# Another order of the SBUF tensors in a two-block transformer kernel

## Chip, cores and metric

The kernel runs on one core of a Trainium2 chip. The metric is device time in microseconds; three runs of the kernel are shown, and their median is taken. All inputs lie in HBM at the start and the output ends there.

## The reference

Two transformer blocks run one after the other on 256 tokens of 1024 features, in float32.

```python
# first block, DEPTH = 2 layers
xn = rms_norm(x, norm_mix[i])
y = moba_attention(...) if i % 3 == 0 else pool_mixer(...)   # layer 0: attention, layer 1: pooling
x = x + y
x = x + squared_relu_mlp(rms_norm(x, norm_mlp[i]), w_up, w_down)   # 1024 -> 4096 -> 1024
# second block, one layer
u = rms_norm_2(h, norm_mix)
z, xbc, dt_raw, q_a, c_kv, k_rope, gate_ssd, gate_mla = split_cols(u @ w_in, IN_SPLITS)
h = h + (sigmoid(gate_ssd) * (ssd_branch(...) @ w_ssd_out) + sigmoid(gate_mla) * (mla_branch(...) @ w_mla_out)) @ w_o
h = h + memory_cross_attention(rms_norm_2(h, ...), rms_norm_2(mem, ...), w_xq, w_xkv, w_xo)
h = h + hierarchical_moe(rms_norm_2(h, ...), ...)     # 32 experts, 2 for each token
return rms_norm_2(h, norm_final)
```

## The kernel before

All the large products up to the experts are **split matmuls**. A float32 operand is written as the sum of two float32r parts, high and low, and a product is made of three matmuls: high x high, high x low, low x high (lines 911 to 913, in `three`). The weights come from HBM in chunks of 1 MB into the four slots of `ring`. ScalarE makes the high part of half a chunk (line 1557) and VectorE the low part (line 2112); both go into `weights_parts`, which has four units of 1024 columns for the high and four for the low parts. TensorE then multiplies a half chunk, 24 or 48 matmuls of 128 x 128 weights with 256 columns each. `xnorm_parts` holds the parts of the normalised rows, `hidden_parts` the parts of the feed-forward layers' hidden values, and `expert_cols` the parts of the first-layer and memory rows: the inputs of both feed-forward layers' first products, of the first three chunks of the second block, of the merged branches and of the memory's keys and values. In most products the weights are the stationary operand and the rows stream past; where values are wanted token by token (`project_split_natural`, the pool mixer), the rows are stationary and `weights_parts` streams.

The order of the work is written out: a plan fixes the order of the chunks, and each engine has its own queue of instructions with semaphore waits. The two feed-forward layers alternate 48 matmuls of the first product (`up`, rows from `expert_cols`) and 48 of the second (`down`, rows from `hidden_parts`), in the loop of `mlp`.

The experts at the end aren't split. Their weights are loaded into pieces of `arena`, `ring` and `expert_raw` in turn (five buffers), and plain float32 matmuls (lines 1487 and 1516) have 32 or 64 token rows as the stationary operand and the weights as the moving one.

The tensors in SBUF are allocated one after the other by `nc.sbuf_tensor`, each at the next multiple of 32 bytes in every partition, from byte 16,512 on. Two tensors can share a place: one is opened and closed at once, and the next one then starts at the same byte.

```python
def three(out, lh, ll, rh, rl, start, stop, **more):
    pe.matmul(out, lh, rh, start=start, stop=False, **more)
    pe.matmul(out, lh, rl, start=False, stop=False, **more)
    return pe.matmul(out, ll, rh, start=False, stop=stop, **more)
```

## Time and profile before

| | |
|---|---|
| runs shown | 1291.67, 1296.78, 1296.94 us; median 1296.78 |
| profiled execution | 1293.73 us, its span 1291.9 us |
| TensorE matmul, busy | 1224.4 us, 95% of the span, 10751 instructions |
| TensorE weight load, busy | 1087.1 us, 84% |
| VectorE, ScalarE, GpSimd, busy | 775.8 us (60%), 629.3 us (49%), 89.1 us (7%) |
| granted TensorE clock | 0.988 of full on the mean |
| DMA | 270.67 MB, 210 GB/s on the mean |

The span runs from the first to the last of the program's instructions in one profiled execution; the execution's own time has 1.8 us around it. Busy time counts an engine's own instructions. Matmuls overlap each other in the engine, so one matmul's duration is longer than the time from its start to the next start.

### The profile page before, as it was taken

Reading aid. Unit: us, or ns where it says so; the run is one execution under the profiler, and the core shown is the slowest. Engines: PE = TensorE matmul, PEld = TensorE weight load, DVE = VectorE, ACT = ScalarE, POOL = GpSimd, SP = SyncE. Lnnn points to the kernel's source line nnn. Section 1 sums busy time; section 2 is a strip of 40 time slices with the busy share of each in tenths; the row PEclk is TensorE's granted clock in tenths of the full one; section 3 lists DMA queues with packets and bytes.
Section 4 is the critical chain, followed back from the end, with each engine's and each line's share of the span. In section 5 each row is a group of like instructions: output and inputs, shape, how many; then the busy total and the mean of one; then the engine's idle time right before and its main releaser. Section 6 shows DMA issues by size and latency. Waiting matters only on the chain.

```text
span 1291.9 us, 26132 instructions
## 1 busy us (share of the span) xinstructions
PE 1224.4 (95%) x10751; PEld 1087.1 (84%) x10751; DVE 775.8 (60%) x1302; ACT 629.3 (49%) x1075; POOL 89.1 (7%) x93
## 2 busy tenths in 40 slices
PE   7999999999999999999999989999999999999862
PEld 7999999999999999999999978899999655555441
DVE  6676655566755566899899888777654621111102
ACT  6565544454644454676656576655543322222112
POOL 0000100000100000000000120011000021212113
PEclk9999999999999999999999999999999999999996
DMA  8653555554455554555453473355543598999994
GB/s 281 202 164 131 172 187 194 179 181 157 138 196 189 177 187 123 167 161 182 151 158 102 140 255 100 117 178 184 175 131 113 226 415 357 384 416 415 414 415 169
DMA packets 149411, 270.67 MB, mean 210 GB/s; under 512 B 11693, under 2 KB 120370, under 8 KB 139326
## 3 DMA queue, kind: packets, MB, share of 16 engines
q1 hardware_dynamic: 143104, 260.72, 57.4%
q0 software_dynamic: 5840, 8.41, 2.1%
q8 instruction: 73, 1.20, 0.4%
q14 instruction: 28, 0.23, 0.1%
q10 hardware_dynamic: 366, 0.12, 0.0%
HBM read 265.01 MB, written 13.11 MB: 215 GB/s over the span
## 4 chain that ended last, share of the span: by engine, by line
PE 78%; DVE 10%; DMA 5%; issue 3%; ACT 2%; SPq 2%; POOL 0%; DVEq 0%; POOLq 0%; ACTq 0%
PE psum L911 19%; PE psum L912 18%; PE psum L913 18%; PE psum L1487 9%; PE psum L1516 4%; DVE weights_parts L2112 2%; DMA arena<-in_w_exp_up 2%; DVE arena L2502 2%; DMA expert_raw<-in_w_exp_up 2%; SPq L817 1%; ACT weights_parts L1557 1%; PE psum L1315 1%; PE psum L1501 1%; PE psum L1438 1%; PE psum L960 1%
## 5 line engine op out<-in xcount | busy, mean ns | idle before, releaser
L2112 DVE TENSOR_TENSOR weights_parts<-ring,weights_parts 128x1024 fp32r<-128x1024 f32 (+3 forms) x312 | 363.3, 1184 | 160.3 <-ACT weights_parts L1557 160.0
L1557 ACT ACTIVATE weights_parts<-ring 128x1024 fp32r<-128x1024 f32 (+3 forms) x312 | 308.8, 1009 | 174.8 <-PE psum L913 174.3
L911 PE MATMUL psum<-xnorm_parts,weights_parts 128*128 128x256 f32 x884 | 255.5, 289 | 5.8 <-DVE xnorm_parts L2261 2.0
L912 PE MATMUL psum<-xnorm_parts,weights_parts 128*128 128x256 f32 x884 | 249.0, 282 | 0.0
L913 PE MATMUL psum<-xnorm_parts,weights_parts 128*128 128x256 f32 x884 | 248.9, 282 | 0.0
L911 PE MATMUL psum<-expert_cols,weights_parts 128*128 128x256 f32 (+1 forms) x688 | 194.4, 283 | 3.3 <-DVE expert_cols L2130 2.1
L912 PE MATMUL psum<-expert_cols,weights_parts 128*128 128x256 f32 (+1 forms) x688 | 192.0, 279 | 0.0
L913 PE MATMUL psum<-expert_cols,weights_parts 128*128 128x256 f32 (+1 forms) x688 | 192.0, 279 | 0.0
L911 PE MATMUL psum<-hidden_parts,weights_parts 128*128 128x256 f32 x640 | 181.3, 283 | 2.7 <-DVE hidden_parts L2570 1.7
L912 PE MATMUL psum<-hidden_parts,weights_parts 128*128 128x256 f32 x640 | 179.8, 281 | 0.0
L913 PE MATMUL psum<-hidden_parts,weights_parts 128*128 128x256 f32 x640 | 179.6, 281 | 0.0
L911 PEld LDWEIGHTS psum<-xnorm_parts,weights_parts 128*128 128x128 f32 x884 | 167.3, 189 | 10.8 <-issue 4.8
L912 PEld LDWEIGHTS psum<-xnorm_parts,weights_parts 128*128 128x128 f32 x884 | 167.3, 189 | 1.1 <-issue 1.0
L913 PEld LDWEIGHTS psum<-xnorm_parts,weights_parts 128*128 128x128 f32 x884 | 167.3, 189 | 0.0
L911 PEld LDWEIGHTS psum<-expert_cols,weights_parts 128*128 128x128 f32 (+1 forms) x688 | 128.7, 187 | 5.0 <-DVE expert_cols L2130 2.3
L912 PEld LDWEIGHTS psum<-expert_cols,weights_parts 128*128 128x128 f32 (+1 forms) x688 | 128.8, 187 | 0.4
L913 PEld LDWEIGHTS psum<-expert_cols,weights_parts 128*128 128x128 f32 (+1 forms) x688 | 128.7, 187 | 0.1
L911 PEld LDWEIGHTS psum<-hidden_parts,weights_parts 128*128 128x128 f32 x640 | 120.5, 188 | 3.5 <-issue 3.5
L912 PEld LDWEIGHTS psum<-hidden_parts,weights_parts 128*128 128x128 f32 x640 | 120.6, 188 | 0.0
L913 PEld LDWEIGHTS psum<-hidden_parts,weights_parts 128*128 128x128 f32 x640 | 120.6, 188 | 0.0
L1487 PE MATMUL psum<-arena 128*64 128x256 f32 (+1 forms) x928 | 76.0, 345 | 10.8 <-DMA arena<-in_w_exp_up 10.8
L1487 PEld LDWEIGHTS psum<-arena 128*64 128x64 f32 (+1 forms) x928 | 45.9, 129 | 38.0 <-DMA arena<-in_w_exp_up 12.6
(416 smaller groups left out, 1731.8 us busy)
## 6 DMA issues: line engine op xcount, KB each, us to landing
ring<-in_mlp_w_up SPq DMA_DIRECT2D x32, 1024.0 KB, 5.4
ring<-in_mlp_w_down SPq DMA_DIRECT2D x32, 1024.0 KB, 4.9
ring<-in_w_in SPq DMA_DIRECT2D x30, 1024.0 KB, 5.4
arena<-in_w_exp_down SPq DMA_DIRECT2D x20, 1024.0 KB, 19.3
arena<-in_w_exp_gate SPq DMA_DIRECT2D x14, 1024.0 KB, 18.0
arena<-in_w_exp_up SPq DMA_DIRECT2D x14, 1024.0 KB, 21.2
ring<-in_attn_w_qkv SPq DMA_DIRECT2D x12, 1024.0 KB, 8.2
ring<-in_w_exp_gate SPq DMA_DIRECT2D x12, 1024.0 KB, 12.6
```

The lines of the kernel that those rows point to most:

```text
L817: sp.dma_start(dst, w[e].rearrange("o p n -> p (o n)")).then_inc(pair_in[buf], 16)
L911: pe.matmul(out, lh, rh, start=start, stop=False, **more)
L912: pe.matmul(out, lh, rl, start=False, stop=False, **more)
L913: return pe.matmul(out, ll, rh, start=False, stop=stop, **more)
L960: mm = pe.transpose(bank(b)[:, dst:dst + P], PROB[at][:, n % at.bufs, src:src + P], ident)
L1315: pe.matmul(o[:, 0:TOK], vh[:, 0, h * VH:(h + 1) * VH], pt[:, 0:TOK], start=True, stop=False, skip_group_check=True)
L1438: return pe.matmul(bank((4 + k) % 8), part, sort[:, tb, :], start=first, stop=last, skip_group_check=True)
L1487: mm = pe.matmul(bank(4 + n % 2)[p0:p0 + b.size, 0:width], x_cols[:, k, :], src, start=(k == 0), stop=(k == KT - 1), skip_group_check=True)
L1516: mm = pe.matmul(bank(n % Y_KEPT)[p0:p0 + b.size, 0:width], acts[:, n % 2, k * b.size:(k + 1) * b.size], raw[buf][2][:, k * D + i * width: ...
L1557: ins = act.activation(high, src, ACT.Copy)
L2112: ins = dve.tensor_tensor(low, src, high.bitcast(F32), ALU.subtract)
L2502: ins = dve.scalar_tensor_tensor(acc[:, sh:], u[:, 0:TOK - sh], col("conv_w_2", tap * (XBC // P) + t), acc[:, sh:], ALU.mult, ALU.add)
```

## The change

The statements that allocate the SBUF tensors stand in another order. No tensor changes its size, its name, its type or its contents, and no instruction is added, removed or moved. `dtn`, `unit_pair`, `std_col`, `smax`, `ssum` and `srec` now come first, then `weights_parts` (shared with `expert_raw`), `dskip`, `xnorm_parts` (shared with `rows_back`), `gain_both` and `place_ids`, `hidden_parts` (shared with `hidden_raw`), `dskip_all`, `arena` (shared with `arena_low`, `expert_cols` and `arena_high`), and then `ring`, `consts` and the rest in their former order. Start bytes of a partition, before and after, worked out from the sizes:

| tensor | before | modulo 512 | after | modulo 512 |
|---|---|---|---|---|
| weights_parts, expert_raw | 52512 | 288 | 17408 | 0 |
| xnorm_parts, rows_back | 96768 | 0 | 50240 | 64 |
| hidden_parts, hidden_raw | 113152 | 0 | 66688 | 128 |
| arena | 145728 | 320 | 75008 | 256 |
| expert_cols | 194880 | 320 | 124160 | 256 |
| ring | 16512 | 128 | 158464 | 256 |

```diff
--- before.py
+++ after.py
@@ -405,53 +405,53 @@
         def sem(name):
             return ctx.enter_context(nc.semaphore(name))
 
-        ring = sb("ring", [P, SLOTS, SLOT])
-        consts = sb("consts_sb", [P, C_N])
+        dtn = sb("dtn", [P, 5, SH])
+        unit_pair = sb("unit_pair", [2 * SH, SH], F32R)
+        std_col = sb("std_col", [P, 2, TB])
+        smax = sb("smax", [P, 3, 2])
+        ssum = sb("ssum", [P, 3, 2])
+        srec = sb("srec", [P, 3, 2])
         with nc.sbuf_tensor("weights_parts", [P, 2 * UNITS * UNIT], F32R) as w_parts:
             pass
         w_raw = sb("expert_raw", [P, 2 * UNITS * UNIT])
-        cols = sb("cols", [P, 2 * P])
         dskip = sb("dskip", [P, ZT])
-        dskip_all = sb("dskip_all", [P, SH])
-        ssd_par = sb("ssd_par", [SH, 4])
-        sin_t = sb("sin_t", [P, TOK])
-        cos_t = sb("cos_t", [P, TOK])
-        x = sb("xres", [P, KT, TOK])
         with nc.sbuf_tensor("xnorm_parts", [P, 2 * KT * TOK], F32R) as x_parts:
             pass
         rows_back = sb("rows_back", [P, 2 * KT * TOK])
+        gain_both = sb("gain_both", [P, KT])
+        place_ids = sb("place_ids", [P, 8], I32)
         with nc.sbuf_tensor("hidden_parts", [P, 4 * 512], F32R) as hid_parts:
             pass
         hid_raw = sb("hidden_raw", [P, 4 * 512])
-        sq = sb("squares", [P, KT, TOK])
-        cb_sb = sb("cb_sb", [P, TOK])
-        std = sb("std", [P, 3, TOK])
-        std_col = sb("std_col", [P, 2, TB])
-        gain_both = sb("gain_both", [P, KT])
-        smax = sb("smax", [P, 3, 2])
-        ssum = sb("ssum", [P, 3, 2])
-        srec = sb("srec", [P, 3, 2])
-        rope_a = sb("rope_a", [P, 2, TOK])
-        rope_b = sb("rope_b", [P, 2, TOK])
-        kpe = sb("kpe", [P, TOK])
-        dta = sb("dta", [SH, 2, TOK])
-        acum_parts = sb("acum_parts", [2 * SH, TOK], F32R)
-        unit_pair = sb("unit_pair", [2 * SH, SH], F32R)
-        dtn = sb("dtn", [P, 5, SH])
-        router_w = sb("router_w", [P, KT, EG + NE])
-        router_b = sb("router_b", [P, EG + NE])
-        zeros = sb("zeros", [P, 512], BF16)
-        eps_col = sb("eps_col", [P, 3])
-        place_ids = sb("place_ids", [P, 8], I32)
-        slot_rows = sb("slot_rows", [P, NB], I32)
-        window_ids = sb("window_ids", [1, NB], I32)
-        expert_ids = sb("expert_ids", [1, NB], I32)
+        dskip_all = sb("dskip_all", [P, SH])
         with nc.sbuf_tensor("arena", [P, ARENA], F32) as arena:
             pass
         sb("arena_low", [P, M_COLS])
         with nc.sbuf_tensor("expert_cols", [P, M_END - M_COLS], F32R) as moe_cols:
             pass
         sb("arena_high", [P, ARENA - M_COLS])
+        ring = sb("ring", [P, SLOTS, SLOT])
+        consts = sb("consts_sb", [P, C_N])
+        cols = sb("cols", [P, 2 * P])
+        ssd_par = sb("ssd_par", [SH, 4])
+        sin_t = sb("sin_t", [P, TOK])
+        cos_t = sb("cos_t", [P, TOK])
+        x = sb("xres", [P, KT, TOK])
+        sq = sb("squares", [P, KT, TOK])
+        cb_sb = sb("cb_sb", [P, TOK])
+        std = sb("std", [P, 3, TOK])
+        rope_a = sb("rope_a", [P, 2, TOK])
+        rope_b = sb("rope_b", [P, 2, TOK])
+        kpe = sb("kpe", [P, TOK])
+        dta = sb("dta", [SH, 2, TOK])
+        acum_parts = sb("acum_parts", [2 * SH, TOK], F32R)
+        router_w = sb("router_w", [P, KT, EG + NE])
+        router_b = sb("router_b", [P, EG + NE])
+        zeros = sb("zeros", [P, 512], BF16)
+        eps_col = sb("eps_col", [P, 3])
+        slot_rows = sb("slot_rows", [P, NB], I32)
+        window_ids = sb("window_ids", [1, NB], I32)
+        expert_ids = sb("expert_ids", [1, NB], I32)
         psum = ctx.enter_context(nc.psum_tensor("psum", [P, 8, 512], F32))
         ytab = nc.dram_tensor("result_rows", (2 * TOK, D), F32, kind="Internal").ap()
 
```

## Rows read from the trace of the kernel before

**Rows 1.** Chain that ended last, by line.
```profile
by line: PE psum L911 18.9%; PE psum L912 18.4%; PE psum L913 18.4%; PE psum L1487 8.8%; PE psum L1516 3.9%; issue 2.7%; DVE weights_parts L2112 2.5%; DMA arena<-in_w_exp_up 1.8%; DVE arena L2502 1.8%; DMA expert_raw<-in_w_exp_up 1.8%; SPq 
```

**Rows 2.** Stretches: us, busy us by engine, granted clock, DMA share, GB/s.
```profile
core 0: us, PE busy (x) PEld busy (x) DVE busy (x) ACT busy (x) POOL busy (x), PEclk, DMA share, GB/s
126.46:310.00 183.54, 182.40 (x1544) 181.53 (x1542) 108.10 (x107) 89.87 (x108) 6.17 (x3) 1.00 0.56 186
...
610.00:746.00 136.00, 135.44 (x1174) 129.61 (x1174) 122.91 (x263) 80.97 (x144) 5.74 (x11) 1.00 0.47 144
...
761.00:842.00 81.00, 76.89 (x557) 67.48 (x558) 63.15 (x131) 50.42 (x129) 0.73 (x1) 1.00 0.39 134
...
1022.00:1270.00 248.00, 229.86 (x2676) 128.62 (x2679) 45.60 (x121) 52.85 (x142) 46.38 (x48) 0.97 0.98 397
```

**Rows 3.** Costliest groups by line: count | busy us, mean ns | idle before.
```profile
L2112 DVE TENSOR_TENSOR weights_parts<-ring,weights_parts 128x1024 fp32r<-128x1024 f32 (+3 forms) x312 | 363.3, 1184 | 160.3 <-ACT weights_parts L1557 160.0
L911 PE MATMUL psum<-xnorm_parts,weights_parts 128*128 128x256 f32 x884 | 255.5, 289 | 5.8 <-DVE xnorm_parts L2261 2.0 <-issue 2.0 <-DVE arena L2502 1.7
...
L911 PE MATMUL psum<-expert_cols,weights_parts 128*128 128x256 f32 (+1 forms) x688 | 194.4, 283 | 3.3 <-DVE expert_cols L2130 2.1 <-DVE expert_cols L2125 1.3
...
L911 PE MATMUL psum<-hidden_parts,weights_parts 128*128 128x256 f32 x640 | 181.3, 283 | 2.7 <-DVE hidden_parts L2570 1.7 <-DVE hidden_parts L2370 1.0
...
L911 PE MATMUL psum<-weights_parts,xnorm_parts 128*128 128x256 f32 x96 | 27.8, 290 | 1.4 <-DVE xnorm_parts L2130 0.8 <-issue 0.5
...
L911 PE MATMUL psum<-weights_parts,expert_cols 128*128 128x256 f32 x64 | 18.1, 282 | 0.0
```

**Rows 4.** Matmuls in time, first feed-forward loop: start us, duration us.
```profile
207.18 0.28 PE L911 MATMUL psum<-hidden_parts,weights_parts 128*128 128x256 f32 x1
...
212.86 0.28 PE L911 MATMUL psum<-expert_cols,weights_parts 128*128 128x256 f32 x1
...
218.46 0.28 PE L911 MATMUL psum<-hidden_parts,weights_parts 128*128 128x256 f32 x1
```

**Rows 5.** Matmuls in time, first projection: 42 starts apart.
```profile
46.96 0.28 PE L911 MATMUL psum<-xnorm_parts,weights_parts 128*128 128x256 f32 x1
...
51.93 0.28 PE L911 MATMUL psum<-xnorm_parts,weights_parts 128*128 128x256 f32 x1
```

**Rows 6.** Matmuls in time, values of the first attention: 42 starts apart.
```profile
77.34 0.28 PE L911 MATMUL psum<-weights_parts,xnorm_parts 128*128 128x256 f32 x1
...
82.25 0.28 PE L911 MATMUL psum<-weights_parts,xnorm_parts 128*128 128x256 f32 x1
```

**Rows 7.** Matmuls in time, values of the memory attention: 42 starts apart.
```profile
933.72 0.28 PE L911 MATMUL psum<-weights_parts,expert_cols 128*128 128x256 f32 x1
...
938.69 0.28 PE L911 MATMUL psum<-weights_parts,expert_cols 128*128 128x256 f32 x1
```

**Rows 8.** Weight loads in time, one-column matmuls of the pool stage.
```profile
311.42 0.19 PEld L913 LDWEIGHTS psum<-weights_parts,xnorm_parts 128*128 128x128 f32 x1
311.54 0.97 PEld L1108 LDWEIGHTS psum<-consts_sb,arena 128*128 128x128 f32 x8
```

**Rows 9.** VectorE, 128x512 with two inputs, by line.
```profile
L2366 DVE SCALAR_TENSOR_TENSOR arena<-psum,arena 128x512 f32<-128x512 f32 x32 | 22.1, 689 | 29.0 <-ACT arena L1751 29.0
L2175 DVE TENSOR_TENSOR xres<-psum,xres 128x512 f32<-128x512 f32 x12 | 8.3, 689 | 18.0 <-PE psum L913 18.0
L2546 DVE TENSOR_TENSOR arena<-rope_a,arena 128x512 f32<-128x512 f32 x8 | 5.5, 692 | 0.3
```

**Rows 10.** Groups of 126 to 310 us, the splits.
```profile
L2112 DVE TENSOR_TENSOR weights_parts<-ring,weights_parts 128x1024 fp32r<-128x1024 f32 x64 | 80.2, 1254 | 58.8 <-ACT weights_parts L1557 58.7
...
L1557 ACT ACTIVATE weights_parts<-ring 128x1024 fp32r<-128x1024 f32 x64 | 67.6, 1057 | 61.6 <-PE psum L913 61.6
```

**Rows 11.** Groups of 1022 to 1270 us, plain float32 matmuls of one form.
```profile
L1487 PE MATMUL psum<-arena 128*64 128x256 f32 x480 | 59.2, 390 | 4.4 <-DMA arena<-in_w_exp_up 4.4
L1487 PE MATMUL psum<-ring,arena 128*64 128x256 f32 x256 | 38.6, 384 | 1.0 <-DMA ring<-in_w_exp_up 1.0
...
L1487 PE MATMUL psum<-expert_raw,arena 128*64 128x256 f32 x192 | 31.0, 384 | 1.1 <-DMA expert_raw<-in_w_exp_up 1.1
```

**Rows 12.** Three stretches of the expert stage, columns as in rows 2.
```profile
1046.20:1062.20 16.00, 16.00 (x212) 8.96 (x202) 3.02 (x8) 3.47 (x11) 3.84 (x4) 1.00 1.02 416
1062.20:1070.20 8.00, 8.00 (x108) 4.62 (x106) 1.41 (x3) 2.12 (x5) 1.50 (x2) 1.00 1.01 412
1070.20:1083.40 13.20, 13.20 (x118) 6.77 (x111) 2.81 (x6) 2.90 (x8) 2.38 (x3) 1.00 1.02 413
```


## Prediction

> **What bounds the kernel now.** I read the page first, then stretches of the run, then single matmul starts. The page says that TensorE is busy for 95% of the span, and of the chain that ended last 18.9 + 18.4 + 18.4 = 55.7% is the three split matmuls of lines 911, 912 and 913: 0.557 x 1291.9 = 720 us [rows 1]. By stretch [rows 2] the program has two parts. Up to 976 us TensorE is nearly always busy, at full granted clock, while DMA carries 0.3 to 0.7 of what it can. From 1022 to 1270 us (the experts) DMA is at 0.98 and moves 397 GB/s; that part is held by transfers as much as by TensorE.
>
> The split matmuls are what an address could touch. Their groups are 884, 688, 640, 96 and 64 instructions on each of the three lines [rows 3], 2372 x 3 = 7116 in all. A matmul's own duration in a trace (279 to 289 ns) overlaps its neighbours; what counts is the time from one start to the next. I take it from starts that lie many matmuls apart in a stretch without waits.
> - rows of hidden_parts streaming past weights_parts: (212.86 - 207.18) us / 48 = 118.3 ns [rows 4]
> - expert_cols streaming past weights_parts: (218.46 - 212.86) / 48 = 116.7 ns [rows 4]; both kinds alternate in the same loop, under the same load on the other engines
> - xnorm_parts past weights_parts: (51.93 - 46.96) / 42 = 118.3 ns [rows 5]
> - weights_parts past xnorm_parts: (82.25 - 77.34) / 42 = 116.9 ns [rows 6]
> - weights_parts past expert_cols: (938.69 - 933.72) / 42 = 118.3 ns [rows 7]
>
> So there are two rates, 116.8 and 118.3, and neither the moving tile nor the stationary one alone decides which: weights_parts as the moving operand has both. The start addresses do sort them. A tensor starts at the next multiple of 32 bytes after the one before, from byte 16,512 of a partition, so before the change weights_parts lies at 288 modulo 512, xnorm_parts and hidden_parts at 0, expert_cols at 320. Moving start minus stationary start, modulo 256, is 224 for each of the three slow pairs and 32 for both fast ones. Nearly every step inside these tensors is a multiple of 512 bytes and changes nothing in that.
>
> **How much could be had.** The nearest floor in this trace is a run of matmuls with the same 128-column 4-byte weight load but one moving column: eight loads in 0.97 us, the last of them lasting 0.19, so (0.97 - 0.19) / 7 = 111.4 ns per load [rows 8]. A matmul that reads new weights each time won't go below that. The mean now is (4764 x 118.3 + 2352 x 116.8) / 7116 = 117.8 ns, 4764 being the matmuls of the slow pairs (2652 + 1920 + 192). So 6.4 ns of each matmul is excess over the load alone, and 1.5 ns is what two placements already differ by.
>
> Not all of 7116 x 117.8 ns = 838 us counts. The chain holds 720 us of it, a share of 0.86. The rest lies where other work paces: from 610 to 746 us VectorE is busy for 122.9 of 136 us, and from 761 to 842 us TensorE is idle for 4.1 us and only in part on these matmuls [rows 2]. So 1 ns per matmul is 7116 x 0.86 = 6.1 us of the end.
>
> **The change part by part.** No instruction is added or removed; only addresses move.
> 1. Split matmuls. By the same count of sizes the new starts are 0 (weights_parts), 64 (xnorm_parts), 128 (hidden_parts), 256 (expert_cols) modulo 512. The differences become 64 for xnorm_parts, 128 for hidden_parts, 256 for expert_cols, and 448 and 256 with the roles turned. None of them was seen before: the trace has only odd multiples of 32, and after the change all are multiples of 64. Bounds: below, all come to the load's 111.4 ns, a gain of 6.4 x 6.1 = 39 us. Above, the excess over the load could double for every pair, a loss of 39 us; nothing excludes it, but the seen spread of 1.5 ns makes it far. The nearest rows are the seen ones: all pairs at the fast one, 116.8, gives 1.0 x 6.1 = 6 us. I take a little more, 116.0 ns, one seventh of the way from there to the floor, because the new differences are aligned to 64 bytes and because each pair now has a difference away from 224. That is 1.8 x 6.1 = 11 us gained. This step is a choice, not a derivation.
> 2. The splits that make the weights: ScalarE at line 1557 and VectorE at line 2112 read ring and write weights_parts, whose starts go from 128 and 288 to 256 and 0. VectorE operations of one shape (128x512, two inputs) on three different sets of tensors last 689, 689 and 692 ns [rows 9], so placement is worth under 1% there. In the first feed-forward stretch VectorE idles 58.8 us and ScalarE 61.6 us waiting [rows 10], so nothing of it reaches the end. If that cover were gone, 1% of the 363 us of line 2112 [rows 3] would cost 3.6 us. I cost it at 0.
> 3. The plain float32 matmuls of the experts read windows in arena and weights in arena, ring and expert_raw, at differences of 0, 64 and 224 modulo 256 now. The same form lasts 390, 384 and 384 ns [rows 11]. They leave no sign of a placement effect above 6 ns in 384, and the stage is held by DMA. Cost 0; half of that sign over the 248 us of the stage would be 2 us either way.
> 4. Transfers. They land in ring at 128 modulo 256, in arena at 64 and in expert_raw at 32, and afterwards all three at 0. In three stretches of the expert stage, in which mostly arena, ring and expert_raw are filled in turn, DMA moved 416, 412 and 413 GB/s [rows 12]. I see no dependence; 1% of 248 us would be 2.5 us. Cost 0.
> Sum: -11 us. The profiled execution had a span of 1291.9 us and 1293.7 us as its time; that is 3.0 us, 0.2%, under the median of the three runs, 1296.8, so the sum goes on either. I put it on the median: 1296.8 - 11 = 1286 us, 0.85% faster.
>
> **A rule against this change.** The two kinds of split matmul take 118.3 and 116.7 ns in one loop [rows 4]. The Trainium skill, page "SBUF — State Buffer", section "Who interferes with whom", gives TensorE two independent read ports, one for the moving operand and one for weight loads, and says that it never waits on anyone; the 16-byte line of its section "Specifications (TRN2)" is met by every start here either way. By that rule the whole change is worth 0 and the time stays at 1296.8. The trace disagrees with it by 1.5 ns a matmul, but with no more than that.
>
> For the transfers, what the trace shows is rows 12. The Trainium skill, page "DMA: Bandwidth & Descriptors", section "How a descriptor splits into AXI transactions", says that a transfer that starts off a 256-byte boundary pays for the bytes below its start; an estimate from it is 4 beats in 256 at the worst, 1.6%, some 4 us of the expert stage. The trace shows no such difference between ring at 128 and expert_raw at 32.
>
> **Rivals.**
> A. *Placement evens out.* The new differences cost as the old ones do on average. By distance from the seen values (32 fast, 224 slow, modulo 256), 64 is nearer the fast one, 128 and 256 are as near to one as to the other. Then xnorm_parts gains 1.5 ns x 2652, hidden_parts 0.75 x 1920, and expert_cols loses 0.75 x 2064: 4.0 + 1.4 - 1.5 = 3.9 us, times 0.86 is 3 us: 1293 us. For it: the effect seen so far is small. The rule of the Trainium skill above would give this outcome too, at 1296.8. Against it: the floor is 6 ns away, and something holds the matmuls off it.
> B. *A collision instead of a relief (slower).* Differences of a whole number of 64-byte lines may put the weight load and the moving stream into the same part of the memory at every step, where now they are half a line apart. Place: the split matmuls, above all expert_cols at 256, where the streams start alike modulo 256. Price: at 119.8 ns for all pairs, as far above the slow rate as the fast one lies below it, a loss of 2.0 x 6.1 = 12 us, 1309 us. It decides above 118.9 ns mean, where the loss passes 6.5 us. For it: all pairs leave the values for which a rate is known. Against it: plain float32 matmuls at difference 0 show nothing [rows 11].
> C. *Most of the excess goes.* All pairs come near 112 to 113.5 ns: 4.3 to 5.8 x 6.1 = 26 to 35 us, 1262 to 1271 us. For it: the load floor of rows 8. Against it: no pair seen shows a mean under 116.7.
>
> **How the numbers follow.** This kernel's measurement tells about 0.5% (6.5 us) from no change. Forecast (mean between 113.6 and 116.7, 1271 to 1290 us): 0.33. A, no change (1290 to 1303): 0.37. B (above 1303): 0.16. C (below 1271): 0.14. The two faster cases hold 0.47, more than A, and the forecast is the likelier of them, so I name 1286. For the sign: faster 0.47, same 0.37, slower 0.16. For a range that holds 8 times in 10 I leave out 0.06 of C, below 1263, and 0.14 of B, above 1304: 1263 to 1304. The forecast's own range is 1271 to 1290.
>
> **What the profile would show.** Right: in the loop of the first feed-forward stage, 48 matmuls of hidden_parts and of expert_cols each take 5.57 us or less where they took 5.68 and 5.60; the instruction counts, the clock and DMA's 412 to 416 GB/s in the expert stage are the same; the stretch from 126 to 310 us is about 1536 x (117.5 - 116.0) = 2.3 us shorter. Step 1 is wrong if these means are at 5.64 or more (A), or above 5.71 (B); steps 2 to 4 are wrong if line 2112 changes by more than 1% or the expert stage by more than 3 us. The share 0.86 is wrong if the end moves by clearly less than the matmuls' means say, with VectorE's line 2112 in the chain instead.

## The result, and the profile after

The changed kernel takes 1299.9 us (median of 17 runs, 1296.5 to 1301.2), the kernel before 1294.9 us beside it (17 runs, 1291.7 to 1297.9). The ratio is 1.0033, with a 95% interval of 1.0024 to 1.0041. It is a little slower, under the 0.5% that I had set as the bound of "same", and on the other side of no change than the 1286 us forecast. The forecast was put on the median of three runs of the kernel before, 1296.8 us; over 17 runs that median is 1294.9. The time lies inside the range of 1263 to 1304.

The page of the changed kernel gives the same instruction counts on every engine; its span is 6.0 us longer (part 1 of the page: busy us, share of the span, instructions; part 4: chain by line).

```profile
span 1297.9 us, 26132 instructions
...
PE 1232.0 (95%) x10751; PEld 1094.7 (84%) x10751; DVE 775.7 (60%) x1302; ACT 629.0 (48%) x1075; POOL 90.3 (7%) x93
...
PE psum L911 19%; PE psum L912 18%; PE psum L913 18%; PE psum L1487 10%; PE psum L1516 5%; DVE weights_parts L2112 2%; DVE arena L2502 2%; DMA arena<-in_w_exp_up 2%; ACT weights_parts L1557 1%; PE psum L1501 1%; PE psum L1315 1%; SPq L817 1%; PE psum L1438 1%; PE psum L960 1%; PE psum L1368 1%
```

TensorE is busy for 7.6 us more, VectorE and ScalarE for the same time. The matmuls in time, first feed-forward loop, as in [rows 4] (start us, duration us):

```profile
207.51 0.28 PE L911 MATMUL psum<-hidden_parts,weights_parts 128*128 128x256 f32 x1
...
213.22 0.28 PE L911 MATMUL psum<-expert_cols,weights_parts 128*128 128x256 f32 x1
...
218.97 0.28 PE L911 MATMUL psum<-hidden_parts,weights_parts 128*128 128x256 f32 x1
```

48 matmuls with rows from hidden_parts take 213.22 - 207.51 = 5.71 us, 119.0 ns each; 48 with rows from expert_cols take 218.97 - 213.22 = 5.75 us, 119.8 ns each. Before, it was 118.3 and 116.7. The fast kind of the loop has become the slow one, and it is now slower than anything seen before. The first projection, 45 starts apart this time, as in [rows 5]:

```profile
47.07 0.28 PE L911 MATMUL psum<-xnorm_parts,weights_parts 128*128 128x256 f32 x1
...
52.37 0.28 PE L911 MATMUL psum<-xnorm_parts,weights_parts 128*128 128x256 f32 x1
```

(52.37 - 47.07) / 45 = 117.8 ns, where it was 118.3. The table gives the mean time from start to start over all matmuls of a pair whose next start follows without a wait, with the count on the three lines, the difference of the two starts modulo 256 bytes, and what the whole pair costs more.

| moving past stationary | count | difference | before | difference | after | in all |
|---|---|---|---|---|---|---|
| xnorm_parts past weights_parts | 2652 | 224 | 118.3 | 64 | 117.6 | -2.0 us |
| hidden_parts past weights_parts | 1920 | 224 | 118.3 | 128 | 118.8 | +0.9 us |
| expert_cols past weights_parts | 2064 | 32 | 116.8 | 0 | 119.8 | +6.2 us |
| weights_parts past xnorm_parts | 288 | 32 | 117.0 | 192 | 115.3 | -0.5 us |
| weights_parts past expert_cols | 192 | 224 | 118.2 | 0 | 119.8 | +0.3 us |

The sum is +4.9 us. In the trace, each feed-forward layer is 2.3 us longer (132.88 to 310.17 us before, 132.29 to 311.88 after; 333.47 to 510.33 and 336.90 to 516.00), and the sort of the tokens by expert (line 1438), which follows the last split matmul, begins at 1021.9 us, where it began at 1015.2: 6.7 us later. That is more than the table gives. Between the two layers, in the pool stage, the granted clock fell in this execution, and not in the one before. A second execution of the same changed kernel (the run "changed, again" below) had the full clock there. Before, changed, changed again:

```profile
314.00:328.00 14.00, 12.38 (x93) 11.71 (x92) 10.68 (x24) 8.38 (x19) 0.00 (x0) 1.00 0.23 76
314.00:328.00 14.00, 12.53 (x85) 11.87 (x85) 9.01 (x19) 7.38 (x15) 0.00 (x0) 0.88 0.23 76
314.00:328.00 14.00, 12.53 (x97) 12.08 (x97) 10.64 (x22) 8.30 (x17) 0.00 (x0) 1.00 0.22 76
```

All three executions have the same 10751 matmuls in the same order, so one and the same matmul can be compared. The table gives by how much the changed kernel falls behind (us) from one matmul to another, the stretches named by their times in the kernel before, beside what the pairs' rates give for the matmuls of the stretch:

| stretch before | changed | changed, again | by the rates |
|---|---|---|---|
| start to 126 | -0.7 | -0.2 | -0.7 |
| 126 to 310, first layer | +2.4 | +2.4 | +2.7 |
| 310 to 335, pool stage | +1.7 | +0.1 | +0.1 |
| 335 to 515, second layer | +2.2 | +2.3 | +2.6 |
| 515 to the sort | +1.0 | +1.1 | +0.5 |

So 1.7 us of the 6.7 are the clock of this one execution. The other 5.0, and the 5.6 of the second execution, go with the placement. After the sort, little is given back: the span is 6.0 us longer; the medians of the 17 runs differ by 5.0. By stretch, columns as in [rows 2]:

```profile
126.46:310.00 183.54, 183.22 (x1530) 182.55 (x1530) 105.96 (x104) 88.31 (x104) 6.16 (x3) 1.00 0.55 181
...
610.00:746.00 136.00, 135.76 (x1183) 129.92 (x1182) 123.54 (x260) 80.38 (x140) 2.87 (x5) 1.00 0.45 138
...
761.00:842.00 81.00, 76.83 (x550) 68.00 (x549) 64.87 (x130) 51.68 (x128) 0.66 (x2) 0.98 0.41 142
...
1022.00:1270.00 248.00, 232.94 (x2616) 132.88 (x2616) 51.15 (x134) 54.81 (x144) 42.91 (x44) 0.97 0.98 404
```

The first stretch holds 1530 matmuls in the same 183.54 us, where it held 1544. The granted clock of 0.98 from 761 to 842 us cost nothing there: the same matmuls take 0.1 us more than in the kernel before. In the last stretch, DMA's share is still 0.98, but it moves 404 GB/s and not 397, although the experts began 6.7 us later. In 60 us in which both kernels do nothing but expert work, before and then after:

```profile
1190.00:1250.00 60.00, 49.43 (x621) 26.80 (x617) 7.82 (x22) 11.22 (x31) 9.71 (x10) 0.94 1.02 415
```

```profile
1190.00:1250.00 60.00, 52.70 (x691) 29.48 (x693) 8.54 (x22) 12.15 (x34) 11.21 (x12) 0.96 1.02 422
```

The same share of DMA, 1.02, now carries 422 GB/s for 415. From the sort to the last store of a result row it is 258.3 us before and 256.0 after. But from that store to the end of the span it is 18.4 us before and 20.0 after (one of the four instructions that gather result rows lasts 2.04 us, where it lasted 0.99), and 20.6 in the second execution; why is open. So two things moved with the placement: the split matmuls lost 5.0 to 5.6 us, and the transfers of the experts gave 2.3 us back by the last store, of which 0.7 reached the end in this pair of executions.

### The profile page after: what moved, and what is told of

Its sections match the earlier page's. It is cut to its first block, busy times and chain, and to the rows that moved or that the text cites. A ratio compares the mean times of both kernels' runs of the same rounds, so it can differ in the third digit from the quotient of the medians.

```text
span 1297.9 us, 26132 instructions
## 1 busy us (share of the span) xinstructions
PE 1232.0 (95%) x10751; PEld 1094.7 (84%) x10751; DVE 775.7 (60%) x1302; ACT 629.0 (48%) x1075; POOL 90.3 (7%) x93
## 4 chain that ended last, share of the span: by engine, by line
PE 80%; DVE 10%; DMA 3%; issue 3%; ACT 3%; SPq 1%; POOL 0%; DVEq 0%; POOLq 0%; ACTq 0%
PE psum L911 19%; PE psum L912 18%; PE psum L913 18%; PE psum L1487 10%; PE psum L1516 5%; DVE weights_parts L2112 2%; DVE arena L2502 2%; DMA arena<-in_w_exp_up 2%; ACT weights_parts L1557 1%; PE psum L1501 1%; PE psum L1315 1%; SPq L817 1%; PE psum L1438 1%; PE psum L960 1%; PE psum L1368 1%
## 5 line engine op out<-in xcount | busy, mean ns | idle before, releaser
L2112 DVE TENSOR_TENSOR weights_parts<-ring,weights_parts 128x1024 fp32r<-128x1024 f32 (+3 forms) x312 | 363.2, 1184 | 163.7 <-ACT weights_parts L1557 163.4
L1557 ACT ACTIVATE weights_parts<-ring 128x1024 fp32r<-128x1024 f32 (+3 forms) x312 | 308.7, 1009 | 177.5 <-PE psum L913 177.2
L911 PE MATMUL psum<-expert_cols,weights_parts 128*128 128x256 f32 (+1 forms) x688 | 196.7, 286 | 3.3 <-DVE expert_cols L2130 2.0
L913 PE MATMUL psum<-expert_cols,weights_parts 128*128 128x256 f32 (+1 forms) x688 | 194.6, 283 | 0.0
L912 PE MATMUL psum<-expert_cols,weights_parts 128*128 128x256 f32 (+1 forms) x688 | 194.6, 283 | 0.0
L911 PEld LDWEIGHTS psum<-expert_cols,weights_parts 128*128 128x128 f32 (+1 forms) x688 | 131.2, 191 | 4.9 <-DVE expert_cols L2130 2.2
L912 PEld LDWEIGHTS psum<-expert_cols,weights_parts 128*128 128x128 f32 (+1 forms) x688 | 131.2, 191 | 0.4
L913 PEld LDWEIGHTS psum<-expert_cols,weights_parts 128*128 128x128 f32 (+1 forms) x688 | 131.2, 191 | 0.1
```

The source lines that it names most:

```text
L1557: ins = act.activation(high, src, ACT.Copy)
L2112: ins = dve.tensor_tensor(low, src, high.bitcast(F32), ALU.subtract)
```

## The experiments

After the result I held theory D: the rate of a split matmul hangs on the difference of the two start addresses modulo 256, and on nothing else of the placement. Its rival P: it hangs on each tensor's own place. Theory T is of the transfers: into starts at multiples of 256 bytes they are faster. Each kernel below is the changed kernel with only the order of allocation changed, unless said otherwise, and each diff is against the changed kernel. Means are taken as in the table above; W, X, H, A stand for the starts of weights_parts, xnorm_parts, hidden_parts, and arena with expert_cols, modulo 512.

### The loss alone undone: expert_cols moved, with arena and ring

W 0, X 64, H 128, A and ring 288.

```diff
         hid_raw = sb("hidden_raw", [P, 4 * 512])
-        dskip_all = sb("dskip_all", [P, SH])
+        router_b = sb("router_b", [P, EG + NE])
         with nc.sbuf_tensor("arena", [P, ARENA], F32) as arena:
...
         consts = sb("consts_sb", [P, C_N])
+        dskip_all = sb("dskip_all", [P, SH])
         cols = sb("cols", [P, 2 * P])
...
         router_w = sb("router_w", [P, KT, EG + NE])
-        router_b = sb("router_b", [P, EG + NE])
         zeros = sb("zeros", [P, 512], BF16)
```

> The changed kernel with arena, and expert_cols in it, 32 bytes further on (288 modulo 512, difference to the weights 32 modulo 256), xnorm_parts and hidden_parts as in the changed kernel. Theory D: expert_cols goes from 119.8 back to 116.8 ns, xnorm_parts and hidden_parts stay at 117.8 and 118.8; 2064 x 3.0 ns = 6.2 us less, less what the transfers lose: 1294 to 1296 us. Rival P says the same of xnorm_parts and hidden_parts but nothing of expert_cols. Rival W, the loss of the changed kernel comes from elsewhere than expert_cols: 1300 us.

Measured: 1293.6 us, ratio to before 0.9995 (0.9984 to 1.0005). expert_cols is back at 117.1 ns, hidden_parts stays at 118.7, xnorm_parts at 117.3. One loop, first feed-forward layer:

```profile
212.45 0.28 PE L911 MATMUL psum<-expert_cols,weights_parts 128*128 128x256 f32 x1
...
218.10 0.28 PE L911 MATMUL psum<-hidden_parts,weights_parts 128*128 128x256 f32 x1
```

This one is at 5.65 / 48 = 117.7 ns, others at 116.8: at one and the same placement there are two rates, each held over whole chunks. The sort begins at 1014.6 us, where it began at 1021.9 and 1020.8 in the two executions of the changed kernel. The move of arena, with expert_cols in it, and of ring by 32 bytes takes the whole loss away; of the rates with weights_parts stationary, that of expert_cols alone changed by more than 0.3 ns.

### All rows at difference 32

W 0, and X, H, A and ring at 32.

```diff
         w_raw = sb("expert_raw", [P, 2 * UNITS * UNIT])
-        dskip = sb("dskip", [P, ZT])
+        gain_both = sb("gain_both", [P, KT])
         with nc.sbuf_tensor("xnorm_parts", [P, 2 * KT * TOK], F32R) as x_parts:
...
         rows_back = sb("rows_back", [P, 2 * KT * TOK])
-        gain_both = sb("gain_both", [P, KT])
-        place_ids = sb("place_ids", [P, 8], I32)
         with nc.sbuf_tensor("hidden_parts", [P, 4 * 512], F32R) as hid_parts:
...
         hid_raw = sb("hidden_raw", [P, 4 * 512])
-        dskip_all = sb("dskip_all", [P, SH])
         with nc.sbuf_tensor("arena", [P, ARENA], F32) as arena:
...
         consts = sb("consts_sb", [P, C_N])
+        dskip = sb("dskip", [P, ZT])
+        place_ids = sb("place_ids", [P, 8], I32)
+        dskip_all = sb("dskip_all", [P, SH])
         cols = sb("cols", [P, 2 * P])
```

> Order of the tensors only: weights_parts at 0, xnorm_parts, hidden_parts and expert_cols all at 32 modulo 512 (moving start minus stationary start is 32 wherever the weights stand still, 224 modulo 256 where they stream). Theory D, the rate of a split matmul hangs on that difference modulo 256 alone: the three main pairs at 116.8 ns, the two pairs in which the weights stream at 118.3; 4572 matmuls gain 1.5 ns over the kernel before, times 0.86 = 6 us, so 1289 us against 1295. Rival P, it hangs on each tensor's own place: hidden_parts and xnorm_parts need not share a rate, and nothing says 116.8; the time stays within 3 us of before. Theory T, transfers into starts at a multiple of 256 bytes are faster in the expert stage: ring and arena are at 32 here, so DMA stays at 415 GB/s there and not at 423.

Measured: 1291.5 us, ratio 0.9977 (0.9966 to 0.9989). The means are 116.8 (xnorm_parts), 117.0 (hidden_parts) and 117.0 (expert_cols). hidden_parts, which had never been seen below 118.2, now shows the fast rate:

```profile
281.06 0.28 PE L911 MATMUL psum<-expert_cols,weights_parts 128*128 128x256 f32 x1
...
286.66 0.28 PE L911 MATMUL psum<-hidden_parts,weights_parts 128*128 128x256 f32 x1
```

5.60 / 48 = 116.7 ns here, for expert_cols; hidden_parts has the same in the 48 that follow (286.66 to 292.26 us). Of the 6 us that were expected, only half is there (3 us). In part that is because some stretches sit at 117.8: with the measured means the pairs give 5.7 us, 4.9 after the share of 0.86. The profiled execution, in which the sort begins 1.6 us earlier than before, shows another part: its granted clock is 0.88 from 314 to 328 us, as in the changed kernel, and the same matmuls lose 1.6 us there. How many of the other runs had it is not known. In the expert stage, ring and arena at 32 and expert_raw at 0 modulo 256 let DMA move 418 GB/s from 1190 to 1250 us, and not the 415 expected.

### The same differences at other places

Three kernels keep the differences 64, 128, 256 of the change and shift everything: by 64 (W 64, X 128, H 192, A and ring 320), by 32 and by 128 modulo 256. A fourth is the changed kernel once more.

Shifted by 64:

```diff
         srec = sb("srec", [P, 3, 2])
+        dskip = sb("dskip", [P, ZT])
         with nc.sbuf_tensor("weights_parts", [P, 2 * UNITS * UNIT], F32R) as w_parts:
...
         w_raw = sb("expert_raw", [P, 2 * UNITS * UNIT])
-        dskip = sb("dskip", [P, ZT])
+        gain_both = sb("gain_both", [P, KT])
+        place_ids = sb("place_ids", [P, 8], I32)
         with nc.sbuf_tensor("xnorm_parts", [P, 2 * KT * TOK], F32R) as x_parts:
...
         rows_back = sb("rows_back", [P, 2 * KT * TOK])
-        gain_both = sb("gain_both", [P, KT])
-        place_ids = sb("place_ids", [P, 8], I32)
+        eps_col = sb("eps_col", [P, 3])
+        ssd_par = sb("ssd_par", [SH, 4])
         with nc.sbuf_tensor("hidden_parts", [P, 4 * 512], F32R) as hid_parts:
...
         cols = sb("cols", [P, 2 * P])
-        ssd_par = sb("ssd_par", [SH, 4])
         sin_t = sb("sin_t", [P, TOK])
...
         zeros = sb("zeros", [P, 512], BF16)
-        eps_col = sb("eps_col", [P, 3])
         slot_rows = sb("slot_rows", [P, NB], I32)
```

Shifted by 32:

```diff
         srec = sb("srec", [P, 3, 2])
+        gain_both = sb("gain_both", [P, KT])
         with nc.sbuf_tensor("weights_parts", [P, 2 * UNITS * UNIT], F32R) as w_parts:
...
         rows_back = sb("rows_back", [P, 2 * KT * TOK])
-        gain_both = sb("gain_both", [P, KT])
         place_ids = sb("place_ids", [P, 8], I32)
+        eps_col = sb("eps_col", [P, 3])
         with nc.sbuf_tensor("hidden_parts", [P, 4 * 512], F32R) as hid_parts:
...
         zeros = sb("zeros", [P, 512], BF16)
-        eps_col = sb("eps_col", [P, 3])
         slot_rows = sb("slot_rows", [P, NB], I32)
```

Shifted by 128:

```diff
         unit_pair = sb("unit_pair", [2 * SH, SH], F32R)
+        dskip_all = sb("dskip_all", [P, SH])
         std_col = sb("std_col", [P, 2, TB])
...
         hid_raw = sb("hidden_raw", [P, 4 * 512])
-        dskip_all = sb("dskip_all", [P, SH])
+        router_w = sb("router_w", [P, KT, EG + NE])
         with nc.sbuf_tensor("arena", [P, ARENA], F32) as arena:
...
         acum_parts = sb("acum_parts", [2 * SH, TOK], F32R)
-        router_w = sb("router_w", [P, KT, EG + NE])
         router_b = sb("router_b", [P, EG + NE])
```

> The changed kernel with weights_parts, xnorm_parts, hidden_parts, arena and ring all 64 bytes further on, so every difference is kept and every place is another. Theory D: the rates of the changed kernel, 117.8 (xnorm_parts), 118.8 (hidden_parts), 119.8 ns (expert_cols). Rival P: at least one of them moves by 0.5 ns or more. Theory T: ring, arena and expert_raw are at 64 modulo 256 now, DMA in the expert stage falls from 423 to 415 GB/s and the kernel gets about 2.5 us slower than the changed one, 1302 us; without T it stays at 1300.

> The changed kernel again, as the partner of the two that follow on one chip: rates 117.8, 118.8, 119.8 ns, DMA at 423 GB/s in the expert stage from 1180 to 1250 us, 1300 us.

> The changed kernel with all large tensors 32 bytes further on: the same differences, so the same rates (theory D), and transfers into starts at 32 modulo 256. Theory T, landing off a multiple of 256 bytes costs 2% of DMA's rate: 414 to 417 GB/s in the expert stage and 2 to 3 us more than the run of the changed kernel beside it. Without T: the same time and 423 GB/s.

> The changed kernel with all large tensors 128 bytes further on: the same differences and rates (theory D). Theory T256, only multiples of 256 bytes are fast: 414 to 417 GB/s in the expert stage and 2 to 3 us more than the changed kernel. Theory T128 or T64, a multiple of 128 or 64 is enough: 423 GB/s and the same time; the 414 GB/s at 64 modulo 256 already speaks against T64.

| kernel | time | ratio to before | rates X, H, expert_cols | 1190 to 1250 us |
|---|---|---|---|---|
| changed, again | 1298.9 | 1.0020 (1.0011 to 1.0028) | 117.6, 118.8, 119.8 | 422 GB/s |
| shifted by 32 | 1301.6 | 1.0043 (1.0030 to 1.0056) | 117.6, 118.8, 119.8 | 414 |
| shifted by 64 | 1301.0 | 1.0045 (1.0029 to 1.0060) | 117.5, 118.8, 119.8 | 414 |
| shifted by 128 | 1300.7 | 1.0041 (1.0028 to 1.0055) | 117.6, 118.8, 119.8 | 415 |

The rows for the transfers, of the changed kernel again and then of the shift by 128:

```profile
1190.00:1250.00 60.00, 53.19 (x703) 29.32 (x701) 8.84 (x23) 12.17 (x34) 10.69 (x11) 0.94 1.02 422
```

```profile
1190.00:1250.00 60.00, 51.60 (x656) 28.38 (x659) 8.37 (x22) 11.68 (x33) 10.20 (x11) 0.94 1.02 415
```

The rates of the three main pairs follow the differences to 0.1 ns, at four different places of the tensors: theory D holds for steps of 32 bytes, and P falls. (The pair with two rates, weights_parts past xnorm_parts at 192, has means from 115.3 to 116.2.) The other differences agree: 32 gives 116.7 with the weights at 288 (before) and at 0 (the two kernels above).

The transfers follow the places: with all three targets (ring, arena, expert_raw) at multiples of 256 bytes they run at 422 GB/s, with none at 414 or 415. A packet of 8 KB takes 310.0 or 310.1 ns on the mean from 1140 to 1220 us with all three, and 314.8 to 316.1 with none. The mixed kernels lie between: 313.4 to 314.3 ns where expert_raw alone is at 0 (the two kernels above and the next), 310.7 where ring and arena are (two kernels further below). The shifts by 128 and by 32, which ran beside the changed kernel, are 1.9 and 2.8 us longer by their medians, and in the profiled executions they need 2.2 and 1.5 us more from the sort to the last store.

### Other differences: 192, 96, 160

W 0, X 192, H 96, A 160, one run only.

```diff
         w_raw = sb("expert_raw", [P, 2 * UNITS * UNIT])
-        dskip = sb("dskip", [P, ZT])
+        slot_rows = sb("slot_rows", [P, NB], I32)
         with nc.sbuf_tensor("xnorm_parts", [P, 2 * KT * TOK], F32R) as x_parts:
...
         rows_back = sb("rows_back", [P, 2 * KT * TOK])
-        gain_both = sb("gain_both", [P, KT])
-        place_ids = sb("place_ids", [P, 8], I32)
+        router_b = sb("router_b", [P, EG + NE])
+        window_ids = sb("window_ids", [1, NB], I32)
+        dskip = sb("dskip", [P, ZT])
         with nc.sbuf_tensor("hidden_parts", [P, 4 * 512], F32R) as hid_parts:
...
         hid_raw = sb("hidden_raw", [P, 4 * 512])
-        dskip_all = sb("dskip_all", [P, SH])
+        gain_both = sb("gain_both", [P, KT])
+        place_ids = sb("place_ids", [P, 8], I32)
         with nc.sbuf_tensor("arena", [P, ARENA], F32) as arena:
...
         consts = sb("consts_sb", [P, C_N])
+        dskip_all = sb("dskip_all", [P, SH])
         cols = sb("cols", [P, 2 * P])
...
         router_w = sb("router_w", [P, KT, EG + NE])
-        router_b = sb("router_b", [P, EG + NE])
         zeros = sb("zeros", [P, 512], BF16)
         eps_col = sb("eps_col", [P, 3])
-        slot_rows = sb("slot_rows", [P, NB], I32)
-        window_ids = sb("window_ids", [1, NB], I32)
         expert_ids = sb("expert_ids", [1, NB], I32)
```

> A look at three differences not yet seen: xnorm_parts 192, hidden_parts 96, expert_cols 160 after weights_parts at 0. If differences count modulo 128 (D128), 96 gives the rate of 224, 118.3, 160 that of 32, 116.8, and 192 that of 64, 117.8. If they count modulo 256 (D256) these are new values: in the changed kernel weights streaming past xnorm_parts, a difference of 192 modulo 256, ran at 113.7 ns in part, so xnorm_parts may come to 113.7.

Measured: 1295.7 us in its one run. xnorm_parts at 192, 42 starts apart; then hidden_parts at 96 and expert_cols at 160, 48 apart:

```profile
111.76 0.28 PE L911 MATMUL psum<-xnorm_parts,weights_parts 128*128 128x256 f32 x1
...
116.52 0.28 PE L911 MATMUL psum<-xnorm_parts,weights_parts 128*128 128x256 f32 x1
...
219.17 0.28 PE L911 MATMUL psum<-hidden_parts,weights_parts 128*128 128x256 f32 x1
...
224.93 0.28 PE L911 MATMUL psum<-expert_cols,weights_parts 128*128 128x256 f32 x1
...
230.63 0.28 PE L911 MATMUL psum<-hidden_parts,weights_parts 128*128 128x256 f32 x1
```

That is 4.76 / 42 = 113.3 ns at 192, 5.76 / 48 = 120.0 at 96 and 5.70 / 48 = 118.8 at 160. So the differences don't count modulo 128: 96 would then have been at 118.3 and 160 at 116.8. And 113.3 is to be had, for some stretches; xnorm_parts' mean is 114.7, some of its chunks being at 117.8.

### All rows at difference 192

W 64, and X, H, A and ring at 256.

```diff
         srec = sb("srec", [P, 3, 2])
+        dskip = sb("dskip", [P, ZT])
         with nc.sbuf_tensor("weights_parts", [P, 2 * UNITS * UNIT], F32R) as w_parts:
...
         w_raw = sb("expert_raw", [P, 2 * UNITS * UNIT])
-        dskip = sb("dskip", [P, ZT])
+        slot_rows = sb("slot_rows", [P, NB], I32)
         with nc.sbuf_tensor("xnorm_parts", [P, 2 * KT * TOK], F32R) as x_parts:
...
         rows_back = sb("rows_back", [P, 2 * KT * TOK])
-        gain_both = sb("gain_both", [P, KT])
-        place_ids = sb("place_ids", [P, 8], I32)
         with nc.sbuf_tensor("hidden_parts", [P, 4 * 512], F32R) as hid_parts:
...
         hid_raw = sb("hidden_raw", [P, 4 * 512])
-        dskip_all = sb("dskip_all", [P, SH])
         with nc.sbuf_tensor("arena", [P, ARENA], F32) as arena:
...
         consts = sb("consts_sb", [P, C_N])
+        gain_both = sb("gain_both", [P, KT])
+        place_ids = sb("place_ids", [P, 8], I32)
+        dskip_all = sb("dskip_all", [P, SH])
         cols = sb("cols", [P, 2 * P])
...
         eps_col = sb("eps_col", [P, 3])
-        slot_rows = sb("slot_rows", [P, NB], I32)
         window_ids = sb("window_ids", [1, NB], I32)
```

> Order only: weights_parts at 64 modulo 256, xnorm_parts, hidden_parts, expert_cols, arena and ring at 0, so every difference with standing weights is 192 modulo 256. Theory D: all three main pairs at 113.7 ns as xnorm_parts showed at 192; 4572 x 4.6 + 2064 x 3.1 = 27 us, times 0.86 = 24 us less than before, and arena and ring at a multiple of 256 bytes give up to 2 us more: 1269 to 1273 us. Rival L, the 113.7 ns is a lucky state of the pipeline and not bound to the difference: hidden_parts or expert_cols stay at 117 to 120 ns and the time is above 1280 us.

Measured: 1282.6 us, ratio 0.9908 (0.9883 to 0.9933), with a spread that the others do not have: 1276.0 to 1286.2 us in six runs. The profiled run shows why; two stretches of it:

```profile
206.18 0.28 PE L911 MATMUL psum<-hidden_parts,weights_parts 128*128 128x256 f32 x1
...
211.83 0.28 PE L911 MATMUL psum<-expert_cols,weights_parts 128*128 128x256 f32 x1
...
403.04 0.28 PE L911 MATMUL psum<-hidden_parts,weights_parts 128*128 128x256 f32 x1
...
408.48 0.28 PE L911 MATMUL psum<-expert_cols,weights_parts 128*128 128x256 f32 x1
```

5.65 us for 48 matmuls in the first layer, 117.7 ns, and 5.44 us in the second, 113.3 ns: the same code, the same addresses, granted clock 1.00 at both. The loop of the first layer runs at 117.8 until 268 us and then at 113.3; that of the second at 113.3 from 337.6 to 463 us and then at 117.8. Both changes fall on a short break in the row of split matmuls (two small matmuls of another kind, 0.5 us), and no unbroken row of them in this kernel goes from one of the two rates to the other. Difference 192 has two rates that last for tens of microseconds. The 1269 to 1273 us that were expected need the lower one throughout: a miss, and on the time rival L (above 1280 us) was right.

### A scan by 4 bytes

Extra matmuls are put in ahead of one chunk: 21 each with xnorm_parts read from 64 starts 4 bytes apart, once in either order, then with one column of the weights for all 128, and with 128 moving columns. The extra results are overwritten; the kernel is longer by that work.

```diff
+                    order = [5 * i % 64 for i in range(64)]
+                    for i, step in enumerate(order if m == 0 else order[::-1]):
+                        for k in range(KT - 1):
+                            scan_one(bank2(b)[:, m, :], high[:, k, :], low[:, k, :], step, k, i % 2)
+                    for k in range(KT - 1):
+                        for r in (xh[:, k, :], xl[:, k, :], xh[:, k, :]):
+                            pe.matmul(bank2(b)[:, m, :], high[:, k, 0:1].to_broadcast([P, P]), r, start=True, stop=True)
+                    for k in range(KT - 1):
+                        for w in (high[:, k, :], high[:, k, :], low[:, k, :]):
+                            pe.matmul(bank2(b)[:, m, 0:P], w, xh[:, k, 0:P], start=True, stop=True)
```

> The changed kernel with extra matmuls whose results are overwritten, ahead of the seventh chunk of the second block's convolution inputs: for each of 64 starts of the moving operand, 4 bytes apart (differences 64 to 316 bytes), 21 matmuls of the same three kinds, once in each half chunk and in opposite orders; then 21 whose weights are one column read 128 times, and 21 with 128 moving columns. Theory D: the rate is a function of the difference with period 256 bytes, the same in both orders, 118.7 at 128 and 160, 113.7 at 192, 118.3 at 224, 119.8 at 256, 116.8 at 288. If only whole 64-byte or 32-byte lines matter the function has steps there; if the two read streams meet in time it changes every 4 to 16 bytes. With one weight column read over and over the weight load has nothing to collide with: 111.7 ns or less if the excess is a collision in memory, unchanged if it is the array's own.

Measured (groups in time, start us, duration us; lines 1153 and 1155 take turns so that groups stay apart):

```profile
897.20 2.68 PE L1153 MATMUL psum<-xnorm_parts,weights_parts 128*128 128x256 f32 x21
899.72 2.73 PE L1155 MATMUL psum<-xnorm_parts,weights_parts 128*128 128x256 f32 x21
902.28 2.54 PE L1153 MATMUL psum<-xnorm_parts,weights_parts 128*128 128x256 f32 x21
904.67 2.54 PE L1167 MATMUL psum<-xnorm_parts,weights_parts 128*128 128x256 f32 x21
907.05 2.46 PE L1170 MATMUL psum<-xnorm_parts,weights_parts 128*128 128x128 f32 x21
```

From one start to the next, over 21: 120.0 ns at difference 104, 121.9 at 84, 113.8 at 64, 113.3 with one weight column, also at 64, so the single column changed nothing there. With 128 moving columns it is 111.7 ns, near the 111.4 of a weight load alone [rows 8]. So even the best rate with 256 columns has some 2 ns over the load. Of the rest of the scan: 96 and 256 are at 120, 128 at 118.7, 224 at 118.2, 288 (32) at 116.7; starts 4 bytes past a 16-byte line are the slowest, 120 to 124 ns, but for one at 118.3; and 112, a new one, comes to 113.3 after its first ten matmuls. 21 matmuls are few: the rate had not settled at some starts, and at 11 of the 64 starts, 64, 160 and 192 among them, the two orders differ by over 1 ns. The scan agrees with the whole kernels on theory D. It can't test the period of 256 bytes, since no two of its starts lie 256 apart. 112 looks like a placement with one good rate.

### All rows at difference 112, by moving the weights by 16 bytes

The weights' parts start at 144 modulo 256, 16 bytes inside a tensor that is 32 bytes longer; X, H, A and ring at 0. The order is unit_pair, dskip_all, weights_parts, std_col, smax, ssum, xnorm_parts, hidden_parts, arena, ring, the rest; and the edit of the tensor is

```diff
-        with nc.sbuf_tensor("weights_parts", [P, 2 * UNITS * UNIT], F32R) as w_parts:
+        with nc.sbuf_tensor("weights_parts", [P, 2 * UNITS * UNIT + 8], F32R) as w_parts:
...
+        w_parts, w_raw = w_parts[:, 4:4 + 2 * UNITS * UNIT], w_raw[:, 4:4 + 2 * UNITS * UNIT]
```

> weights_parts starts 16 bytes further inside its own (by 32 bytes longer) tensor, at 144 modulo 256; xnorm_parts, hidden_parts, expert_cols, arena and ring at 0: every difference with standing weights is 112. Theory D with the scan: 115.5 ns for the three main pairs without the two-state behaviour of 192, 118.5 where the weights stream; (4572 x 2.8 + 2064 x 1.3) ns x 0.86 = 13 us less than before, 1281 us, with a narrower spread over runs than at 192. If the two states come at 112 too, the means of single stretches split as at 192.

Measured: 1303.2 us, ratio 1.0060 (1.0047 to 1.0073). A miss, and on the other side.

```profile
157.70 0.28 PE L912 MATMUL psum<-expert_cols,weights_parts 128*128 128x256 f32 x1
...
163.46 0.28 PE L912 MATMUL psum<-hidden_parts,weights_parts 128*128 128x256 f32 x1
```

5.76 / 48 = 120.0 ns, the rate of difference 96 or 256, throughout the two feed-forward loops; the mean of xnorm_parts is 119.3, with many chunks at 118.3. In the scan, 112 had been made by moving the rows by 16 bytes and leaving the weights on a 32-byte line. So below 32 bytes the difference alone does not tell, and theory D needs a limit. To see whether it is that, or the length of the runs, came the next one.

### Long runs, one placement after the other

168 matmuls per placement in place of 21, with nine placements in either order, among them 112 in both ways. Again the extra work makes the kernel longer.

A pair in the list gives by how many 4-byte words the weights' and the rows' starts are moved; None stands for one weight column.

```diff
+                tests = [(0, 12), (4, 16), (0, 32), (0, 0), (0, 40), (0, 8), (0, 48), (None, 8), (None, 48)]
...
+                    for i, (ws, xs) in enumerate(tests if m == 0 else tests[::-1]):
+                        for rep in range(8):
+                            for k in range(KT - 1):
...
+                        pe.matmul(out, zeros[:, 0:P], zeros[:, 0:TOK], start=True, stop=True)
```

> The changed kernel with extra matmuls at the same point as in the scan, results overwritten: nine runs of 168 split matmuls in each half chunk, the second half in the opposite order, each run begun after one bf16 matmul. Differences 112 (weights at 0, rows at 112 modulo 256), 112 again (weights at 16, rows at 128), 192, 64, 224, 96, 256, then one weight column read 128 times with rows at 96 and at 256. If the rate has more than one lasting state at one difference: 192 and 64 show 113.3 and 117.8 and stay in one for the whole run. If below 32 bytes the difference alone does not tell (theory D fails there): 113.3 at 112 with the weights at 0 and 120.0 with the weights at 16. If the excess over 113.3 ns is the weight load meeting the moving stream in memory: 113.3 in both broadcast runs whatever the difference, against 120 at 96 and at 256 with true weights.

Measured, groups in time (start us, duration us; from one group's start to the next there are 169 matmuls, with the one that separates them):

```profile
576.51 19.34 PE L1166 MATMUL psum<-xnorm_parts,weights_parts 128*128 128x256 f32 x168
...
595.73 20.40 PE L1164 MATMUL psum<-xnorm_parts,weights_parts 128*128 128x256 f32 x168
...
616.01 20.03 PE L1166 MATMUL psum<-xnorm_parts,weights_parts 128*128 128x256 f32 x168
...
635.92 20.03 PE L1164 MATMUL psum<-xnorm_parts,weights_parts 128*128 128x256 f32 x168
...
675.84 20.39 PE L1164 MATMUL psum<-xnorm_parts,weights_parts 128*128 128x256 f32 x168
...
716.38 19.30 PE L1164 MATMUL psum<-xnorm_parts,weights_parts 128*128 128x256 f32 x168
735.57 19.31 PE L1166 MATMUL psum<-xnorm_parts,weights_parts 128*128 128x256 f32 x168
754.75 20.40 PE L1166 MATMUL psum<-xnorm_parts,weights_parts 128*128 128x256 f32 x168
775.04 19.85 PE L1164 MATMUL psum<-xnorm_parts,weights_parts 128*128 128x256 f32 x168
...
875.24 19.30 PE L1166 MATMUL psum<-xnorm_parts,weights_parts 128*128 128x256 f32 x168
```

The first row is difference 112 with the weights on their line: (595.73 - 576.51) / 169 = 113.7 ns. The second is 112 with the weights moved by 16 bytes: (616.01 - 595.73) / 169 = 120.0. The third is 192 at 117.8 ns, the fourth 64 (117.8 as well), the fifth 96 (120). The last row is 192 again, in the other order, and takes 19.30 us for its group where it took 20.03: both rates of 192 in one run, with the same addresses. In the reverse order 112 gives the same two values, 113.7 and 120.0, by the place of the weights. So it is the 16 bytes that told the miss from the scan: at one difference, 113.7 ns with the moving operand off its 32-byte line and the stationary one on it, 120.0 the other way round.

The four rows from 716.38 to 775.04 read one weight column for all: with the rows at 96, at 256, and then, in the reverse order, at 256 and at 96. They take 19.19 / 169 = 113.6 ns, 113.5, 120.1 and 116.7. I had supposed that the addresses of the 128 weight columns meet those of the rows, and expected 113.3 in all four. With one column there is nothing of that kind, yet two of the four are slower. But the other two do have 113.5, at differences that gave 120.0 each time with true weights. So the idea is neither confirmed nor ruled out: with a single column the difference no longer fixes the rate, and what does is open.

### The rows moved by 16 bytes, the weights on their line

W 0, and the parts in xnorm_parts, hidden_parts and arena start 16 bytes inside tensors that are 32 bytes longer, at 112 modulo 256; ring at 0. The order is unit_pair, weights_parts, std_col, smax, ssum, xnorm_parts, router_b, dskip, hidden_parts, slot_rows, srec, arena, dskip_all, ring, the rest; and the parts become

```diff
+        x_parts, rows_back = (t[:, 4:4 + 2 * KT * TOK] for t in (x_parts, rows_back))
...
+        hid_parts, hid_raw = (t[:, 4:4 + 4 * 512] for t in (hid_parts, hid_raw))
...
+        arena, moe_cols = arena[:, 4:4 + ARENA], moe_cols[:, 4:4 + M_END - M_COLS]
```

> weights_parts at 0 modulo 256, xnorm_parts, hidden_parts and arena (expert_cols with it) 16 bytes further inside tensors 32 bytes longer, at 112 modulo 256: the difference 112 with the weights at 0 and the rows at 16 modulo 32, the case that held 113.3 ns in both long runs. If the long runs carry over: 113.3 ns for the three main pairs and no second state, (4572 x 5.0 + 2064 x 3.5) ns x 0.86 = 26 us less than before, less up to 1 us in the pairs where the weights stream: 1269 to 1272 us, with a spread over runs of 3 us or less. If 113.3 ns is a state there too and not the only one: 1275 to 1290 us with a spread as at 192 (10 us). If rows off a 32-byte start cost something of their own: above 1295 us.

Measured: 1273.7 us (1273.0 to 1275.4 in five runs), before 1294.5 beside it; ratio 0.9841 (0.9824 to 0.9857). It beats both kernels, with the same 26132 instructions. The first feed-forward loop:

```profile
203.34 0.28 PE L914 MATMUL psum<-hidden_parts,weights_parts 128*128 128x256 f32 x1
...
208.78 0.28 PE L914 MATMUL psum<-expert_cols,weights_parts 128*128 128x256 f32 x1
...
214.22 0.28 PE L914 MATMUL psum<-hidden_parts,weights_parts 128*128 128x256 f32 x1
```

5.44 us for 48 of either kind, 113.3 ns. It is so throughout the two loops, but for the first matmuls behind each break: the first 24 have a mean of 115.1 to 116.3. The means are 114.2, 113.8 and 113.7 ns for the three pairs with weights_parts stationary. With the roles turned it is 120.0 and 120.1: 288 x 3.0 + 192 x 1.9 = 1.2 us lost. There the stationary rows are the ones off their line, at a difference of 144; in the kernel with the weights moved by 16 bytes, with the same 144 and the moving operand off, it was 118.6 and 118.7. The count of gains is 2652 x 4.1 + 1920 x 4.5 + 2064 x 3.1 = 25.9 us, less 1.2 is 24.7, and the sort begins 19.0 us earlier, at 996.2: a share of 0.77. Matched matmul by matmul, the two loops bring 5.9 us each, all that the rates give; the matmuls from 610 to 746 us of the kernel before bring 2.2 of 3.6 us, and those from 761 to 842 nothing of 1.7:

```profile
126.46:310.00 183.54, 181.96 (x1592) 181.07 (x1591) 113.07 (x117) 94.96 (x117) 6.17 (x3) 1.00 0.56 185
610.00:746.00 136.00, 131.79 (x1163) 125.51 (x1164) 125.36 (x264) 85.54 (x148) 11.80 (x21) 1.00 0.52 161
```

In the first feed-forward stretch 1592 matmuls fit where 1544 did, and TensorE remains busy throughout. From 610 to 746 us it now idles 4.2 us, while VectorE has gone from 122.91 to 125.36 us of 136 (in a fixed window that begins 14 us later in the program's work): part of that stretch is no longer TensorE's.

## Why the prediction was wrong

**Step 1, the size and the sign.** The step that failed is the choice of 116.0 ns as the mean of the new differences, "because the new differences are aligned to 64 bytes and because each pair now has a difference away from 224". The mean went from 117.8 to 118.5 ns. Neither reason was in the rows; both came from two observed points. In the first loop, 5.71 and 5.75 us for 48 are past the 5.64 that the prediction named as its sign of failure, and the stretch from 126 to 310 us is 2.4 us longer where 2.3 less was forecast. The measured map, modulo 256, with the weights stationary and all starts on 32-byte lines, is:

| 0 | 32 | 64 | 96 | 128 | 160 | 192 | 224 |
|---|---|---|---|---|---|---|---|
| 119.8 | 116.7 or 117.8 | 117.8 or 113.4 | 120.0 | 118.8 | 118.7 | 113.3 or 117.8 | 118.3 |

(160 has 117.4 in a few chunks.) There is no order in it by distance or by 64-byte alignment. 224 is in the middle. The change took expert_cols from the second best value to nearly the worst, 3.0 ns in 2064 matmuls, and that one term (6.2 us) is the result; undone alone it is gone (0.9995). The observation that the difference modulo 256 sorts the rates was right, and four placements confirm it. That the time fell inside the wide range confirms nothing of the sum, whose sign was wrong.

**The rivals.** A, the placement evens out, is nearest to the time, but its terms do not hold: xnorm_parts gained 0.7 ns and not 1.5, hidden_parts lost 0.5 where it was to gain 0.75, and expert_cols lost 3.0 and not 0.75. B had the right place and price, "above all expert_cols at 256" and 119.8 ns; but that holds for this tensor and not for all, and so its 1309 us was too much. Its mechanism, a collision of the two streams, is not shown. C's level of 112 to 113.5 ns exists, at 192 and 112; with this change's differences two stretches of xnorm_parts (113.3) and, near it, three of the four of weights_parts past xnorm_parts in the first attention (114) show it.

**The share of 0.86.** It is a mean over stretches in which it is near 1 and others where it is less. The two feed-forward loops gave 4.6 of the 5.2 us that the rates say for the loss, and all of the gain in the last experiment; the stage from 761 to 842 us gave next to nothing of either. With 0.86 the pairs' +4.9 us would have moved the end by 4.2. The split part ended 5.0 us later, the clock of the pool stage taken off, and 5.6 in the second execution. So one share for all terms was too low for a loss that lies for the most part in these loops (some 1500 of the 2064 matmuls of expert_cols); the profiled executions differ by 0.6 us even so. For the gain over all stretches in the last experiment 0.77 was measured. What was predicted as its sign of failure, VectorE's line 2112 further up in the chain, did not come.

**Steps 2 and 3.** Right. Line 2112 is busy for 363.2 us, where it was 363.3, and line 1557 for 308.7 and 308.8. The plain float32 matmuls of the experts last 391, 384 and 384 ns in the three groups of [rows 11], where it was 390, 384 and 384.

**Step 4.** The cost of 0 was wrong, by 2.3 us to the last store of the stage, though less than the 3 us that the prediction set as its sign; 0.7 of it reached the end in the profiled pair. [rows 12] compare targets at 128, 64 and 32 modulo 256, and none at 0, so that they could not show the difference: there are two classes, multiples of 256 bytes and all else, and the three stretches are all in the second: the shifts by 32, 64 and 128 have one rate. The estimate "1% of 248 us would be 2.5 us" was about the right size, and I set it to 0.

## What to carry to other kernels

When a long run of matmuls reloads its weights each time, take the time from start to start over some 48 of them, and compare it between pairs of tensors: if it differs for the same shapes, the placement is a free parameter, and one run of a scan tells more than reasoning from two points. Here the same instructions take 1273.7 to 1303.2 us by the order of the allocation and a shift of 16 bytes. Where a stage is held by DMA, let the targets in SBUF start at multiples of 256 bytes (here 2 us of 258). Before a difference of a few microseconds between two profiled executions is put down to a change, compare their granted clock stage by stage: here it was 1.7 of 6.7 us.

Two points do not make a rule: a price for an address that the trace has not shown is a range and not a direction. And rows that agree show independence only if they cover both classes.

## What the runs showed of the hardware

- The split matmuls (128 x 128 float32r weights, 256 columns, weights reloaded each time, granted clock 1.00) last 113.3 to 120.0 ns from start to start by placement alone. Three levels recur, 113.3, 116.7 and 120.0 ns, which are 272, 280 and 288 cycles of the 2.4 GHz level: steps of 8 cycles. The others (117.8, 118.3, 118.8) lie between. The Trainium skill, page "SBUF — State Buffer", section "Who interferes with whom", has TensorE's two read ports independent and never waiting; a rate that hangs on the difference of the two operands' starts does not fit that, and for this kind of matmul it is worth up to 6.7 ns in 120, 2.3% of the kernel.
- At differences 192, 64 and 32 a rate can be one of two and stay so for tens of microseconds (117.8 and 113.3 at 192, in one execution). In the kernel with all at 192 it changed only across a break in the row of matmuls; what chooses it is open. At 112 with the weights on a 32-byte line, only 113.3 was seen as the settled rate; the first 24 matmuls behind a break average up to 116.3.
- What in the hardware makes the dependence is open too. Neither tensor's own place at 32-byte steps does (three shifts). With a single weight column read 128 times all three levels are still there, but no longer by the difference (at 256, 113.5 and 120.1).
- Where ring, arena and expert_raw all start at multiples of 256 bytes, DMA moves 422 GB/s; with none of them there, 414 or 415. The mean of an 8 KB packet from 1140 to 1220 us is 310 ns and 315 to 316. In the last kernel, with ring and expert_raw on such a line and arena at 112, it is 311.7 ns. The Trainium skill, page "DMA: Bandwidth & Descriptors", section "How a descriptor splits into AXI transactions", names the 256-byte boundary, for reads; the prediction's estimate from it was at most 1.6%, and the 1.7% in GB/s here is close to that. But by the same count (an estimate) a start at 32 would cost a quarter of one at 128, and the shifts by 32, 64 and 128 all cost the same.
- In the pool stage (314 to 328 us) the granted clock was 0.88 in one execution of the changed kernel and 1.00 in another, with TensorE busy for 12.53 of 14 us in both; the lower one cost 1.7 us.
